# A fourth expert of fixed place, a fixed list of ranks, and another order of ScalarE's work in the middle norm of a two-layer diffusion step

## The chip, the cores and the metric

One Trainium2 chip, one core of it. The metric is the device time of one execution in microseconds (us), the median of several; all data are 32-bit floats. The engines are TensorE (PE), VectorE (DVE), ScalarE (ACT), GpSimd (POOL) and SyncE (SP), which here issues nearly all weight loads. Sixteen DMA engines move what SP, ACT and POOL issue.

## The reference

Two layers are run over 384 tokens: 128 of a context group and 256 of a sample group. Width is 1024.

```python
for l in range(2):
    h = x * (1 + sc1) + sh1                      # adaLN shift and scale of cond
    out = even_mixer(h) if l == 0 else hyena_mixer(h)
    x = layer_norm(ALPHA * x + g1 * out)
    h = x * (1 + sc2) + sh2
    y = moe_ffn(h)                               # router shared by both layers
    x = layer_norm(ALPHA * x + g2 * y)
```

`moe_ffn` scores 16 experts in 4 groups, takes the best group of each token and in it the best 2 experts, and sums `silu(t @ w_gate) * (t @ w_up) @ w_down` of both with their normalised weights. Gate and up matrices are 1024 x 512, the down matrix 512 x 1024, so each of the three is 2 MB, and an expert 6 MB. The even mixer is retention beside differential attention; the hyena mixer is a projection to 3072 channels (`hy_w_in`), a short convolution, a long one by DFT, and an output projection.

## The kernel before, in words

The program is written out by hand for each engine, with semaphores between them. Its stages are: modulation and projections (to about 200 us), mixer (to 277), output projection, norm and router (to 330), the expert stage of layer 0 (to about 595), the middle norm (to 636), the hyena mixer of layer 1 (to 869), its output projection and router (to 930), the expert stage of layer 1 (to 1218), and the last norm.

**Expert stage.** Each token has two of the 16 experts. DVE (`dve_moe`) finds them, counts tokens per expert, and gives every expert a run of blocks of 32 rows, at least one. The experts stand in places 0 to 15: experts 0, 1 and 2 (`FIRST = 3`) always have places 0, 1 and 2. The other 13 are ranked by their count (`square`, `rank`), and the list in `keep[:, K_RANK:]` says which rank goes to which place. Before the change `position_ranks()` gives [9, 8, 7, 10, 6, 5, 11, 4, 3, 12, 2, 1, 0] (rank 0 is the lightest). `table` holds the first block of each place, `order` the expert at each place.

PE turns the normalised activations back to token rows (six groups of transposes, L850, semaphore `htok_mm`), which ACT copies to `h_tok`. Blocks 0 and 1 are picked out of `h_tok` by a product (L870, `pick_mm`). For all others POOL (`pool_moe`) scatters the token rows to `slot_rows` in HBM with six indirect DMAs (L545, semaphore `scattered`, indices `idx`), waits for them, and then reads each block back, two blocks ahead (L557, `row_in0` and `row_in1`). PE (`pe_moe`) runs over the places and, in a loop, over the blocks of each: L885 is gate and up, L878 turns the next block's rows, L892 is down. ACT stores each block's result to `slot_rows` (L1331), for which it waits for `scattered` too. At the end POOL gathers both rows of every token (L585).

**Weight queue.** SP issues one matrix per DMA, in program order (`expert_matrix`, L478), and waits ahead of each until its room is free. There are 11 rooms of 2 MB. The gate and up matrices of a place take one of four pairs of rooms, (0, 1), (3, 4), (6, 7) or (9, 10), in turn; the down matrix takes room 2, 5 or 8 in turn. `expert_through(layer, p, j)` waits until the blocks of place p are through gate and up (j below 2) or through down (j = 2). So the down matrix of place p waits for place p - 3, gate and up for place p - 4. Rooms 9 and 10 lie over the activations `hT` and over `h_tok`: place 3 is the first to use them. Its gate waits for the transposes (`htok_mm`), its up matrix until `h_tok` has been read (`scattered`, `pick_mm`) and the first rows are back (`row_in0`). `load_moe` issues experts 0, 2 and 1 ahead of the sort, then waits for `table_rdy` and `order_rdy`, and then goes over places 3 to 15. After the stage of layer 0 SP goes on with the ada and hy_in matrices of layer 1.

**Middle norm.** For each of three tiles of 128 tokens ACT (`act_norm`) scales the first gathered row (L1103), DVE (`dve_norm`) adds the second (L1192, `combine`), forms the residual and its statistics (L1196 to L1200, `total`), ACT takes the root (L1107), DVE its reciprocal (L1204, `spread`), ACT writes the normalised tile (L1109), and PE turns it to channels (L664). PE also runs two ada products there (L623) and then the hyena projection (L951). DVE's order is combine 0, total 0, combine 1, spread 0, total 1, combine 2, spread 1, total 2, spread 2. POOL waits for the third tile and then issues the loads of the DFT tables and of the norm's rows (L1569 to L1572) and others.

Of the kernel before, what the change touches and what calls it, by code (L numbers as in the profile page):

```python
# [24 lines left out]
NT = 3  # L25
# [23 lines left out]
PAIR_SLOTS = [(0, 1), (3, 4), (6, 7), (9, 10)]  # L49
# [51 lines left out]
K_ID, K_TRI, K_ONE, K_KEYG, K_KEYE, K_WF, K_LEFT, K_J, K_RANK, K_BEFORE, K_FOLD, K_SLOT = 0, 128, 256, 384, 388, 404, 407, 408, 409, 422, 678, 694  # L101
K_N, K_ALL = 694, 694 + 2 * BLK

FIRST = 3
SORTED = NE - FIRST

M_RELF, M_RELB, M_MF, M_MB, M_XI, M_XB, M_RC, M_RS, M_DC, M_DS = (
# [2 lines left out]
DFT_N = 1280  # L110


def position_ranks():

    ranks, light, heavy = [0], 1, SORTED - 1
    while light <= heavy:
        for _ in range(2):
            if light <= heavy:
                ranks.append(light)
                light += 1  # L120
        if light <= heavy:
            ranks.append(heavy)
            heavy -= 1
    return ranks[::-1]


def constants():

    i = np.arange(P)
    keep = np.zeros((P, K_ALL))  # L130
# [8 lines left out]
    keep[:, K_WF + 2] = 2 / n_smp  # L139
    keep[:, K_LEFT] = P - 1 - i  # L140
    keep[:, K_J] = i
    keep[:, K_RANK:K_RANK + SORTED] = position_ranks()
    keep[:, K_FOLD:K_FOLD + NE] = (i[:, None] % 32 == np.arange(NE)[None, :])
    keep[:, K_SLOT:K_SLOT + 2 * BLK] = np.arange(2 * BLK)
    keep[:, K_BEFORE:K_BEFORE + NE * NE] = np.tril(np.ones((NE, NE)), -1).reshape(-1)
# [45 lines left out]
def trunk_program(nc, a, out):  # L191

    ctx = ExitStack()
    with ctx:
# [902 lines left out]
        def act_norm(act):  # L1097

            scale, shift = mod_cols(2)
            act_ada(act, 1, 1, bank[1])  # L1100
            for t in range(NT):
                act.wait_ge(gathered[t], 32)
                act.activation(ln_sum(1, t), ln_sum(1, t), ACT.Copy, scale=wsel[:, 0, t:t + 1]).then_inc(ln_first, 1)  # L1103

            def normal(t):
                act.wait_ge(ln_var, t + 1)
                act.activation(sd[:, t:t + 1], mv[:, t, 1:2], ACT.Sqrt, bias=eps_col, scale=1.0).then_inc(ln_sd, 1)  # L1107
                act.wait_ge(ln_rstd, t + 1)
                act.activation(x[:, t, :], ln_sum(1, t), ACT.Identity, bias=nmr[:, t:t + 1], scale=rstd[:, t:t + 1]).then_inc(x_rdy, 1)  # L1109

            def channels(t, half):
                g = 0 if t == 0 else 1
                act.wait_ge(xT_mm, KT + 2 * t + half + 1)
                for k in range(4 * half, 4 * half + 4):
                    last = act.activation(hT[:, k, t * P:(t + 1) * P], norm_place(t, k), ACT.Identity,
                                          bias=shift(k, g), scale=scale(k, g))
                last.then_inc(hT_act, 1)

            normal(0)
            normal(1)  # L1120
            act.wait_ge(modT_rdy, modulation_due(2))
            channels(0, 0)
            channels(0, 1)
            normal(2)
            channels(1, 0)
            channels(2, 0)
# [330 lines left out]
        def _(sp):  # L1457
# [22 lines left out]
            def load_moe(layer, first):  # L1480

                for e in (0, 2, 1):
                    if e == 2 and layer == 0:
                        sp.wait_ge(cT_mm, KT)
                        sp.wait_ge(out_done, 16 * OUT_DMAS)
                    if e == 2 and layer == 1:
                        sp.wait_ge(inv_dve, KT)
                        sp.wait_ge(lnrow_in, ROWS_DUE[2])
                    for j in range(3):
                        n = first + 3 * e + j  # L1490
                        if SLOT[n] == STAGING:
                            sp.wait_ge(modT_mm, (COLUMN_PAIRS.index((0, 4)) + 1, len(COLUMN_PAIRS))[layer])
                            sp.wait_ge(gate_out[2 * layer], 64)
                            sp.wait_ge(gate_out[2 * layer + 1], 64)
                        elif SLOT[n] < STAGING:
                            sp.wait_ge(*used(PREVIOUS[n]))
                        expert_matrix(sp, layer, e, first + 3 * e, j)
                sp.wait_ge(table_rdy, layer + 1)
                sp.wait_ge(order_rdy, layer + 1)

                for place in range(FIRST, NE):
                    e = sp.value_load(order[0:1, place:place + 1], min_val=FIRST, max_val=NE - 1)
                    for j in range(3):
                        if j == 2:
                            expert_through(layer, place - len(DOWN_SLOTS), 2)
                        elif place == len(PAIR_SLOTS) - 1:
                            if j == 0:
                                sp.wait_ge(htok_mm, 6 * (layer + 1))
                            else:
                                sp.wait_ge(scattered, 16 * 6 * (layer + 1))  # L1510
                                sp.wait_ge(pick_mm, layer + 1)
                                sp.wait_ge(MS[layer]["row_in0"], 32)
                        elif j == 0:
                            expert_through(layer, place - len(PAIR_SLOTS), 0)
                        expert_matrix(sp, layer, e, first + 3 * place, j)
# [484 lines left out]
```

## Time and profile before

| what | us |
|---|---|
| three runs | 1262.17, 1263.42, 1265.58 |
| their median | 1263.42 |
| the profiled execution | 1261.68 |
| its span, first to last instruction | 1260.0 |

The profile is of one execution. The span is what its page and its trace divide up; the execution's own time lies 1.68 us over it and 1.74 us under the median. PE is busy for 1001.1 us (79%), VectorE 416.3, ScalarE 235.3, GpSimd 190.4; the DMA engines move 344.60 MB, a mean of 273 GB/s. Of the chain that ended last 56% are PE's, 18% DMA, 12% VectorE's. In the slices that the page prints, a digit is the busy share in tenths. In a timeline the bracket at the end says how long the engine had been idle and what released it.

### The profile page before, as it was taken

Reading aid. Unit: us, or ns where it says so; the run is one execution under the profiler, and the core shown is the slowest. Engines: PE = TensorE matmul, PEld = TensorE weight load, DVE = VectorE, ACT = ScalarE, POOL = GpSimd, SP = SyncE. Lnnn points to the kernel's source line nnn. Section 1 sums busy time; section 2 is a strip of 40 time slices with the busy share of each in tenths; the row PEclk is TensorE's granted clock in tenths of the full one; section 3 lists DMA queues with packets and bytes.
Section 4 is the critical chain, followed back from the end, with each engine's and each line's share of the span. In section 5 each row is a group of like instructions: output and inputs, shape, how many; then the busy total and the mean of one; then the engine's idle time right before and its main releaser. Section 6 shows DMA issues by size and latency. Waiting matters only on the chain.

```text
span 1260.0 us, 23997 instructions
## 1 busy us (share of the span) xinstructions
PE 1001.1 (79%) x9435; PEld 555.0 (44%) x9435; DVE 416.3 (33%) x1146; ACT 235.3 (19%) x469; POOL 190.4 (15%) x383
## 2 busy tenths in 40 slices
PE   0899999789779886797399999898977999674830
PEld 0444446554435543454155554444443555342510
DVE  0220014875612121122443434544551222110207
ACT  0401002331411211211241111110141212110202
POOL 1200000200032221222120000001012222111231
PEclk9899999899789998999699998899978999887975
DMA  9985442867489999999995231342646769999973
GB/s 321 383 286 182 152 141 93 319 234 323 178 306 392 403 396 407 397 406 386 395 378 203 76 134 34 133 199 87 257 184 208 297 227 396 407 399 415 390 283 132
DMA packets 79884, 344.60 MB, mean 273 GB/s; under 512 B 9206, under 2 KB 9673, under 8 KB 67532
## 3 DMA queue, kind: packets, MB, share of 16 engines
q1 hardware_dynamic: 57108, 289.30, 59.5%
q0 software_dynamic: 14672, 43.36, 9.9%
q10 hardware_dynamic: 8040, 11.01, 2.6%
q8 instruction: 48, 0.79, 0.3%
q14 instruction: 16, 0.13, 0.0%
HBM read 320.02 MB, written 23.63 MB: 273 GB/s over the span
## 4 chain that ended last, share of the span: by engine, by line
PE 56%; DMA 18%; DVE 12%; ACT 4%; issue 3%; another core or an unknown queue 2%; SPq 2%; POOL 1%; POOLq 0%; ACTq 0%; DVEq 0%
PE bank L885 12%; PE bank L678 11%; PE bank L951 10%; DMA ring<-in_moe_w_up_dram 7%; PE bank L892 7%; PE bank L804 7%; DMA arena<-in_moe_w_down_dram 4%; DMA ring<-in_ada_w_dram 2%; DMA slot_rows<-arena,idx 2%; DMA ring<-in_moe_w_down_dram 2%; PE bank L623 1%; DMA arena<-slot_rows,idx 1%; SPq L1470 1%; PE bank L1025 1%
## 5 line engine op out<-in xcount | busy, mean ns | idle before, releaser
L885 PE MATMUL bank<-ring,arena 128*32 128x256 f32 x2304 | 143.5, 405 | 38.6 <-DMA ring<-in_moe_w_up_dram 37.1
L678 PE MATMUL bank<-ring,arena 128*128 128x512 f32 x336 | 144.9, 593 | 1.0 <-ACT arena L1085 1.0
L885 PE MATMUL bank<-arena 128*32 128x256 f32 x1984 | 116.0, 387 | 19.9 <-DMA arena<-in_moe_w_up_dram 19.9
L1437 DVE TENSOR_TENSOR arena<-arena,bank 128x64 f32<-128x64 f32 x136 | 27.4, 201 | 305.1 <-ACT arena L1323 305.1
L951 PE MATMUL bank<-arena,ring 128*128 128x384 f32 x384 | 124.6, 487 | 0.0
L885 PEld LDWEIGHTS bank<-ring,arena 128*32 128x32 f32 x2304 | 77.9, 117 | 98.7 <-issue 55.7
L892 PE MATMUL bank<-ring,arena 128*32 128x256 f32 x1536 | 95.5, 390 | 28.0 <-DVE arena L1439 24.6
L678 PEld LDWEIGHTS bank<-ring,arena 128*128 128x128 f32 x336 | 63.6, 190 | 80.5 <-issue 79.3
L951 PEld LDWEIGHTS bank<-arena,ring 128*128 128x128 f32 x384 | 72.7, 190 | 51.7 <-issue 1.6
L885 PEld LDWEIGHTS bank<-arena 128*32 128x32 f32 x1984 | 65.0, 112 | 66.2 <-issue 27.9
L804 PE MATMUL bank<-ring,arena 128*128 128x512 f32 x192 | 83.2, 593 | 1.3 <-DVE arena L1972 1.3
L623 PE MATMUL bank<-ring,small 128*32 128x256 f32 x768 | 52.7, 435 | 38.1 <-DMA ring<-in_ada_w_dram 38.1
L557 POOL DMA_DIRECT2D arena<-slot_rows x140 | 70.8, 506 | 70.9 <-POOL arena L567 43.1
L892 PEld LDWEIGHTS bank<-ring,arena 128*32 128x32 f32 x1536 | 46.2, 112 | 60.6 <-DVE arena L1439 34.2
L1454 DVE COPY arena<-bank 64x256 f32<-64x256 f32 x68 | 28.3, 417 | 101.0 <-PE bank L892 101.0
L1326 ACT ACTIVATE arena<-bank 64x256 f32<-64x256 f32 x68 | 25.9, 381 | 188.4 <-PE bank L892 188.4
L566 POOL TENSOR_TENSOR small<-small 128x1 f32<-128x1 f32 x66 | 12.4, 188 | 316.2 <-PE bank L878 306.3
L804 PEld LDWEIGHTS bank<-ring,arena 128*128 128x128 f32 x192 | 36.2, 190 | 45.7 <-issue 44.0
L1323 ACT ACTIVATE arena<-bank 128x128 f32<-128x128 f32 x68 | 18.8, 277 | 195.7 <-PE bank L885 187.5
L623 PEld LDWEIGHTS bank<-ring,small 128*32 128x32 f32 x768 | 27.5, 125 | 62.0 <-issue 50.3
L1323 ACT ACT_TABLE_LOAD x34 | 43.6, 1283 | 47.2 <-issue 47.2
L892 PE MATMUL bank<-arena 128*32 128x256 f32 x608 | 36.7, 382 | 11.6 <-DVE arena L1439 9.7
(342 smaller groups left out, 1062.1 us busy)
## 6 DMA issues: line engine op xcount, KB each, us to landing
ring<-in_ada_w_dram SPq DMA_DIRECT2D x24, 2048.0 KB, 17.9
ring<-in_moe_w_down_dram SPq DMA_DIRECT2D x22, 2048.0 KB, 27.4
ring<-in_moe_w_gate_dram SPq DMA_DIRECT2D x16, 2048.0 KB, 28.6
ring<-in_moe_w_up_dram SPq DMA_DIRECT2D x16, 2048.0 KB, 34.1
arena<-in_moe_w_gate_dram SPq DMA_DIRECT2D x16, 2048.0 KB, 34.5
arena<-in_moe_w_up_dram SPq DMA_DIRECT2D x16, 2048.0 KB, 39.9
arena<-in_moe_w_down_dram SPq DMA_DIRECT2D x10, 2048.0 KB, 39.3
ring<-in_ev_w_in_dram SPq DMA_DIRECT2D x7, 2048.0 KB, 14.8
```

The lines of the kernel that those rows point to most:

```text
L557: pool.dma_start(slot_ahead[odd][h * BLK:(h + 1) * BLK, :], slots[bass.ds(block * BLK, BLK), h * 512:(h + 1) * 512]).then_inc(S[f"row_in{o ...
L623: pe.matmul(b[32 * j:32 * j + 32, 0:HALF], condT[:, 2 * k:2 * k + 32], slot8(chunks[j // 2])[:, k, j % 2 * HALF:j % 2 * HALF + HALF], star ...
L678: last = pe.matmul(bank[3 * (c % 2) + t], hT[:, k, t * P:(t + 1) * P], slot8(n)[:, k, :], start=k == 0, stop=k == KT - 1)
L804: last = pe.matmul(bank[2 * t + half], src[:, k, t * P:(t + 1) * P], slot8(n0 + half)[:, k, :], start=k == 0, stop=k == KT - 1)
L885: last = pe.matmul(bank[1][q * BLK:(q + 1) * BLK, 0:HALF], slot_inT[:, k, :], both[:, :, k, q * P:(q + 1) * P], start=k == 0, stop=k == KT ...
L892: last = pe.matmul(bank[5][tile * BLK:(tile + 1) * BLK, 0:HALF], act_T[:, f, :], slot4(s + 2)[:, f, q * HALF:(q + 1) * HALF], start=f == 0 ...
L951: last = pe.matmul(bank[c % 3][:, 0:T], slot8(n)[:, k, (c % 4) * P:(c % 4 + 1) * P], hT[:, k, :], start=k == 0, stop=k == KT - 1)
L1025: last = pe.matmul(b[:, P:T], spec[:, comp, 1 + m, js], dft[:, o:o + 256], start=i == 0, stop=i == 3)
L1323: act.activation(silu_g, bank[1][:, 0:P].rearrange("p (r f) -> p f r", f=FT), ACT.Silu).then_inc(S["silu"], 1)
L1326: act.activation(slot_out[odd][:, HALF:2 * HALF], bank[5][2 * BLK:4 * BLK, 0:HALF], ACT.Copy).then_inc(S["evac_act"], 1)
L1437: dve.tensor_tensor(act_rows[:, two, :], silu_g[:, two, :], up, ALU.mult).then_inc(S["gated"], 1)
L1454: dve.tensor_copy(slot_out[odd][:, 0:HALF], bank[5][0:2 * BLK, 0:HALF]).then_inc(S["evac_dve"], 1)
```

## The change

`FIRST` becomes 4: expert 3 always stands at place 3, and 12 experts are ranked. `load_moe` issues the three matrices of expert 3 ahead of the loop over the ranked places: the gate behind `htok_mm` alone, ahead of `table_rdy`; then the up matrix behind the same semaphores as before; then the down matrix behind place 0's blocks; and only then it waits for `order_rdy`. The list of ranks is written down as twelve numbers. In `act_norm` the scaling of a tile's first row becomes `first_row(t)`, and the third of them stands behind `normal(0)`.

```diff
--- before.py
+++ after.py
@@ -101,7 +101,7 @@
 K_ID, K_TRI, K_ONE, K_KEYG, K_KEYE, K_WF, K_LEFT, K_J, K_RANK, K_BEFORE, K_FOLD, K_SLOT = 0, 128, 256, 384, 388, 404, 407, 408, 409, 422, 678, 694
 K_N, K_ALL = 694, 694 + 2 * BLK
 
-FIRST = 3
+FIRST = 4
 SORTED = NE - FIRST
 
 M_RELF, M_RELB, M_MF, M_MB, M_XI, M_XB, M_RC, M_RS, M_DC, M_DS = (
@@ -110,18 +110,7 @@
 DFT_N = 1280
 
 
-def position_ranks():
-
-    ranks, light, heavy = [0], 1, SORTED - 1
-    while light <= heavy:
-        for _ in range(2):
-            if light <= heavy:
-                ranks.append(light)
-                light += 1
-        if light <= heavy:
-            ranks.append(heavy)
-            heavy -= 1
-    return ranks[::-1]
+PLACE_RANKS = [9, 8, 5, 10, 7, 6, 4, 11, 1, 0, 2, 3]
 
 
 def constants():
@@ -139,7 +128,7 @@
     keep[:, K_WF + 2] = 2 / n_smp
     keep[:, K_LEFT] = P - 1 - i
     keep[:, K_J] = i
-    keep[:, K_RANK:K_RANK + SORTED] = position_ranks()
+    keep[:, K_RANK:K_RANK + SORTED] = PLACE_RANKS
     keep[:, K_FOLD:K_FOLD + NE] = (i[:, None] % 32 == np.arange(NE)[None, :])
     keep[:, K_SLOT:K_SLOT + 2 * BLK] = np.arange(2 * BLK)
     keep[:, K_BEFORE:K_BEFORE + NE * NE] = np.tril(np.ones((NE, NE)), -1).reshape(-1)
@@ -1098,7 +1087,8 @@
 
             scale, shift = mod_cols(2)
             act_ada(act, 1, 1, bank[1])
-            for t in range(NT):
+
+            def first_row(t):
                 act.wait_ge(gathered[t], 32)
                 act.activation(ln_sum(1, t), ln_sum(1, t), ACT.Copy, scale=wsel[:, 0, t:t + 1]).then_inc(ln_first, 1)
 
@@ -1116,7 +1106,10 @@
                                           bias=shift(k, g), scale=scale(k, g))
                 last.then_inc(hT_act, 1)
 
+            first_row(0)
+            first_row(1)
             normal(0)
+            first_row(2)
             normal(1)
             act.wait_ge(modT_rdy, modulation_due(2))
             channels(0, 0)
@@ -1495,7 +1488,15 @@
                         elif SLOT[n] < STAGING:
                             sp.wait_ge(*used(PREVIOUS[n]))
                         expert_matrix(sp, layer, e, first + 3 * e, j)
+                sp.wait_ge(htok_mm, 6 * (layer + 1))
+                expert_matrix(sp, layer, 3, first + 9, 0)
                 sp.wait_ge(table_rdy, layer + 1)
+                sp.wait_ge(scattered, 16 * 6 * (layer + 1))
+                sp.wait_ge(pick_mm, layer + 1)
+                sp.wait_ge(MS[layer]["row_in0"], 32)
+                expert_matrix(sp, layer, 3, first + 9, 1)
+                expert_through(layer, 0, 2)
+                expert_matrix(sp, layer, 3, first + 9, 2)
                 sp.wait_ge(order_rdy, layer + 1)
 
                 for place in range(FIRST, NE):
@@ -1503,13 +1504,6 @@
                     for j in range(3):
                         if j == 2:
                             expert_through(layer, place - len(DOWN_SLOTS), 2)
-                        elif place == len(PAIR_SLOTS) - 1:
-                            if j == 0:
-                                sp.wait_ge(htok_mm, 6 * (layer + 1))
-                            else:
-                                sp.wait_ge(scattered, 16 * 6 * (layer + 1))
-                                sp.wait_ge(pick_mm, layer + 1)
-                                sp.wait_ge(MS[layer]["row_in0"], 32)
                         elif j == 0:
                             expert_through(layer, place - len(PAIR_SLOTS), 0)
                         expert_matrix(sp, layer, e, first + 3 * place, j)
```

SP's queue in the expert stage of layer 0, from the last matrix of experts 0, 2 and 1 on. Before:

```order
L478 DMA ring<-in_moe_w_down_dram 128x4096 [waits gate_out1,gate_out0,modT_mm]
L1502 TENSOR_LOAD order [waits order_ready,table_ready]
L1502 ISA x2
L478 ISA [waits htok_mm]
L478 DMA arena<-in_moe_w_gate_dram 128x4096
L478 DMA arena<-in_moe_w_up_dram 128x4096 [waits row_in0_0,pick_mm,scattered]
L1474 TENSOR_LOAD table
L1474 ISA x2
L478 ISA [waits down_mm_0]
L478 DMA ring<-in_moe_w_down_dram 128x4096
```

And of the change:

```order
L467 DMA ring<-in_moe_w_down_dram 128x4096 [waits gate_out1,gate_out0,modT_mm]
L467 DMA arena<-in_moe_w_gate_dram 128x4096 [waits htok_mm]
L467 DMA arena<-in_moe_w_up_dram 128x4096 [waits pick_mm,row_in0_0,scattered,table_ready]
L1467 TENSOR_LOAD table
L1467 ISA x2
L467 DMA ring<-in_moe_w_down_dram 128x4096 [waits down_mm_0]
L1503 TENSOR_LOAD order [waits order_ready]
```

The gate has moved ahead of the table and the order, and the order is waited for behind the down matrix.

ACT in the middle norm, from the first scaling on. Before:

```order
L1103 ACTIVATE arena<-arena,small 128x1024 [waits gathered0]
L1103 ACTIVATE arena<-arena,small 128x1024 [waits gathered1]
L1103 ACTIVATE arena<-arena,small 128x1024 [waits gathered2]
L1107 ACT_TABLE_LOAD
L1107 ACTIVATE small<-small 128x1 [waits ln_var]
L1109 ACTIVATE x<-arena,small 128x1024 [waits ln_rstd]
L1107 ACTIVATE small<-small 128x1 [waits ln_var]
L1109 ACTIVATE x<-arena,small 128x1024 [waits ln_rstd]
```

And of the change:

```order
L1093 ACTIVATE arena<-arena,small 128x1024 [waits gathered0]
L1093 ACTIVATE arena<-arena,small 128x1024 [waits gathered1]
L1097 ACT_TABLE_LOAD
L1097 ACTIVATE small<-small 128x1 [waits ln_var]
L1099 ACTIVATE x<-arena,small 128x1024 [waits ln_rstd]
L1093 ACTIVATE arena<-arena,small 128x1024 [waits gathered2]
L1097 ACTIVATE small<-small 128x1 [waits ln_var]
L1099 ACTIVATE x<-arena,small 128x1024 [waits ln_rstd]
```

The table load, the first root and the first normalised tile now stand ahead of the wait for the third gather.

## Rows read from the trace of the kernel before

**Rows 1.** busy tenths in 40 slices of 31.5 us, DMA engines, from the page
```profile
DMA  9985442867489999999995231342646769999973
```

**Rows 2.** the chain that ended last: start us, us, what
```profile
1061.74 45.80 DMA ring<-in_moe_w_up_dram
```

**Rows 3.** stretches: us, busy of each engine, granted clock, DMA share, GB/s
```profile
332.00:345.00 13.00, 11.13 (x44) 7.37 (x42) 10.85 (x51) 4.96 (x6) 0.00 (x0) 0.72 0.00 0
347.00:350.50 3.50, 3.40 (x20) 0.68 (x12) 0.09 (x1) 0.04 (x1) 2.58 (x4) 0.63 1.10 356
...
357.00:361.40 4.40, 3.96 (x76) 2.25 (x72) 0.79 (x3) 0.38 (x1) 0.00 (x0) 1.00 0.89 360
367.50:592.00 224.50, 187.71 (x3101) 106.02 (x3100) 48.24 (x187) 40.90 (x78) 56.20 (x129) 0.95 1.01 396
968.00:983.00 15.00, 13.03 (x227) 7.51 (x229) 4.21 (x17) 3.06 (x7) 4.58 (x11) 1.00 0.14 37
1021.00:1035.00 14.00, 12.92 (x232) 7.47 (x228) 3.50 (x13) 2.98 (x6) 4.01 (x10) 1.00 0.19 49
1036.00:1210.00 174.00, 122.47 (x1972) 67.39 (x1968) 30.85 (x120) 25.99 (x50) 34.74 (x80) 0.89 1.01 400
```

**Rows 4.** SyncE's queue in time, around the fourth expert: start us, us, instruction
```profile
348.43 0.35 SPq L478 DMA_DIRECT2D arena<-in_moe_w_gate_dram  x1
365.95 0.34 SPq L478 DMA_DIRECT2D arena<-in_moe_w_up_dram  x1
```

**Rows 5.** GpSimd in time, the row scatter of layer 0 [idle before <- releaser]
```profile
345.21 1.02 POOL L545 DMA_INDIRECT slot_rows<-arena,idx  x1 [69.57 <-DVE idx L1412]
...
351.64 0.96 POOL L545 DMA_INDIRECT slot_rows<-arena,idx  x1 [0.31 <-issue]
363.14 2.09 POOL L557 DMA_DIRECT2D arena<-slot_rows  x4 [10.53 <-DMA slot_rows<-arena,idx]
```

**Rows 6.** DMA queues from 350.5 to 357: packets, MB, share
```profile
q1 hardware_dynamic: 115, 1.88, 74.3%
q0 software_dynamic: 111, 0.43, 16.5%
```

**Rows 7.** TensorE at the first rows read back, both layers; a stretch's clock
```profile
366.94 0.66 PE L878 MATMUL bank<-keep,arena 64*128 64x64 f32 x4 [4.18 <-POOL arena L567]
...
960.31 0.66 PE L878 MATMUL bank<-keep,arena 64*128 64x64 f32 x4 [7.33 <-POOL arena L567]
960.90 3.42 PE L892 MATMUL bank<-ring,arena 128*32 128x256 f32 x32
...
969.06 1.93 PE L892 MATMUL bank<-ring,arena 128*32 128x256 f32 x32 [0.89 <-DVE arena L1439]
...
956.00:960.00 4.00, 0.00 (x0) 0.00 (x0) 0.82 (x4) 0.28 (x1) 2.63 (x6) 0.64 0.44 100
```

**Rows 8.** SyncE's queue in time, layer 1, down matrices of places 5 and 6
```profile
1034.38 0.33 SPq L478 DMA_DIRECT2D arena<-in_moe_w_down_dram  x1
...
1047.02 0.33 SPq L478 DMA_DIRECT2D ring<-in_moe_w_down_dram  x1
```

**Rows 9.** all engines in time, the middle norm and what follows
```profile
622.42 1.28 ACT L1107 ACT_TABLE_LOAD   x1
...
624.11 0.17 DVE L1204 RECIPROCAL small<-small 128x1 f32<-128x1 f32 x1 [3.22 <-ACT small L1107]
...
636.39 0.59 POOL L1569 DMA_DIRECT2D arena<-in_c_dft_dram  x1 [25.25 <-ACT x L1109]
...
642.82 3.49 PE L951 MATMUL bank<-arena,ring 128*128 128x384 f32 x10
```

**Rows 10.** DMA queues: q1 from 606.1 to 636, then q0 and q1 from 640.4 to 649.5
```profile
q1 hardware_dynamic: 4249, 8.57, 77.2%
...
q0 software_dynamic: 710, 1.97, 59.1%
q1 hardware_dynamic: 718, 1.45, 44.7%
```

## Prediction

> **What bounds the kernel now.** I read the 40 slices of the page first, then the chain that ended last, then busy time by stretch around the two expert stages, then single instructions and each DMA queue's bytes there. The slices show the DMA engines at nine tenths in slices 12 to 20 and 33 to 37 (counted from 0, 31.5 us each): these are the two expert stages, the first with the loads that follow it [rows 1]. The chain agrees: a long link there is a wait for an expert matrix that had been issued 46 us before it landed, so the queue was deep and the DMA engines were the limit [rows 2]. Look next at where they are not full. From 332 to 345 they move nothing. From 347 to 361.4 they are full or nearly so, and this is where the row scatter lies. From 367.5 to 592 they are full at 396 GB/s. In the second expert stage they have two holes, at 968 to 983 and 1021 to 1035, and are full again from 1036 to 1210 [rows 3]. So a microsecond saved ahead of 367 in the first expert stage is kept to the end of it. In the second, TensorE sets the time up to the end of place 2's seven blocks at 1034, and the DMA engines after it.
>
> **Gate matrix ahead of the scatter.** Now the fourth gate is issued at 348.43 and the up matrix after it at 365.95 [rows 4]. The gate has to know the sort's answer and so starts just when POOL issues the scatter: six indirect DMAs, 345.21 to 351.64, waited for until 363.14 [rows 5]. Six times 128 rows of 4 KB are 3.15 MB. While the gate flows, its queue moves 1.88 MB against 0.43 MB of the scatter [rows 6]. After the change the gate waits only for the transposes of the token rows, which end at about 336, when the DMA engines stand still [rows 3]. Its 2.1 MB take some 5.5 us and are through before 345. They cost nothing: their cover is that idle stretch, and if it were gone they would be back where they are now.
>
> What the scatter gains: its bytes begin at about 347, and the engines then carry 3.15 MB in place of 5.25 MB. At the 360 GB/s that they show with the scatter alone (357 to 361.4), it ends at 355.7, at 396 GB/s at 355.0, where it now ends at 361.4 [rows 3]. This is 5.7 to 6.4 us. The bare bytes of the gate at 396 GB/s are 5.3 us, the lower end. The upper end is 8.4: the last of the six is issued at 351.64 [rows 5], and its own 0.52 MB take 1.3 us at 396 GB/s, so nothing ends before 353.0. I take **6.3 us** in each layer, near what the two rates give. The Trainium skill (DMA: Bandwidth & Descriptors, section "Anatomy of one DMA — SWDGE (gpsimd) path") gives about 2.0 us and the bytes at 436 GB/s for one such DMA. An estimate by that page has the scatter landed 9.2 us after its first issue, at 354.4, a gain of 8.1 us, by which the sum would be some 3 us lower; the trace shows 360 and 396 GB/s, so I stay with the rows.
>
> *First expert stage.* The up matrix waits for the scatter and for the first rows read back; it goes out 6.3 us sooner, at about 359.6. All that follows is one full queue until 636, so the whole stage ends 6.3 us sooner. TensorE, which waits 4.18 us for rows at 366.94 [rows 7], has slack there. Term: **-6.3**.
>
> *Second expert stage.* Up to 1034 TensorE counts. At 960.31 it has waited 7.33 us for rows; then the next 32 products of the down matrix take 3.42 us where those at 969.06 take 1.93, since the granted clock had gone down in the wait, 0.64 from 956 to 960 (between the levels of 1.2 and 2.4 GHz) [rows 7]. Rows come 6.3 us sooner, a wait of 1.0 us is left, and the 1.5 us of the lower clock go too: 7.8 us. If the clock falls all the same, 6.3.
>
> **Fixed expert, fixed ranks.** By the reference's own routing of its inputs, expert 3 has 4 blocks in layer 0 and 3 in layer 1. Blocks per place were, in layer 0, 1 1 3 2 2 2 4 1 1 5 1 1 6 1 1 1, and become 1 1 3 4 2 2 1 5 2 1 1 6 1 1 1 1. In layer 1, 5 1 7 2 1 1 3 1 1 3 1 1 4 1 1 1 become 5 1 7 3 2 1 1 3 1 1 1 4 1 1 1 1. Bytes are the same, so only an emptied queue can cost. SP issues in order, and the place to look is the down matrix of place 6, which waits until place 3 is done. In layer 1 place 5's down is issued at 1034.38 and place 6's at 1047.02, 12.6 us later for two blocks, so a block is 6.32 us [rows 8]. With three blocks it is 19.0 us. Between them three matrices flow; 31 matrices take 177 us to the end (1034.4 to about 1212), 5.7 each, so the queue is empty after 17.1. Term: **+1.9**. In layer 0 place 3 ends at about 385.2 + 4 x 6.4 = 410.8, and the queue holds nine matrices of 5.8 us from 360.8, until 413 at least: nothing. The heaviest places (5 blocks, 6 blocks) are followed by 9 matrices that need no slot of theirs, over 50 us against 39 us: nothing. The vector engine's seven small operations over 13 x 13 become 12 x 12; I count them at nothing. The order list is now waited for behind the down matrix of place 3, long after it is written: nothing.
>
> **Middle norm.** VectorE stands 3.22 us before the first reciprocal because ScalarE scales the third tile's rows, loads the root's table (1.28 us) and only then takes the first root [rows 9]. With the root ahead of the third scaling this wait goes; what is late next is the third gather, which has arrived by then. So the three normalised tiles come 3.2 us sooner. But the DMA engines are full here. TensorE's next long piece starts at 642.82 and needs the first hy_in matrix. From 606.1 on, four ada matrices and this one must pass, 10.49 MB; at 636 8.57 MB have, and the rest lands at about 641 [rows 10]. So even in the best case only 1.4 us are won. And POOL's own loads (DFT tables and so on) are issued when the last tile is ready, at 636.39 [rows 9]; from 640.4 on they move 1.97 MB, and the matrices' queue moves only 1.45 MB from 640.4 to 649.5 [rows 10]. When they begin 3.2 us sooner, at 637.2, the hy_in matrix still lacks 1.46 MB: the same 9.1 us, so it lands at about 646.3, and TensorE starts 3.5 us later than now. Bounds -1.4 and +4; I take **+3.5**, since the row is for these very loads. After it come TensorE's own long products, without gaps, and the delay stays.
>
> **Sum:** -6.3 + 3.5 - 7.8 + 1.9 = **-8.7 us**. The profiled execution took 1261.68 us, of which the span is 1260.0; it becomes 1253.0. It stood 1.74 us below the median of the runs, 1263.42, so for the median I say **1254.7**.
>
> **The rivals.**
> 1. *The norm's gain isn't eaten.* If POOL's loads share more evenly with the matrices or the hy_in matrix lands before they begin, the term is -1.4 in place of +3.5: 1249.8. For it: a chain that clearly waits on ScalarE. Against it: the queue's bytes. Chance 0.24.
> 2. *The scatter's landing is its own.* It is one mechanism with its place at 351 to 362: six DMAs whose descriptors software writes, to scattered rows in HBM, could need their 11 us with nothing beside them. Then both stages keep their start, and the norm's +3.5 and the empty queue's +1.9 stand alone: 1268.8. It decides the sign where the scatter gains under 2.7 us a layer, since two layers must cover the other 5.4. For it: the scatter's queue crawled at 0.43 MB in 6.5 us. Against it: once the gate was through, it moved at 360 GB/s. Chance 0.06.
> 3. *The scatter gains about half,* 3 us a layer, since its writes spread badly: -3 + 3.5 - 3 + 1.9, or 1262.8, no change. Chance 0.10.
> 4. *Place 3's longer stay costs more:* blocks at the lower clock, about 8.2 us as from 960.90 to 969.06 [rows 7], make the hole at place 6 in layer 1 7.4 us in place of 1.9: 1260.2. Against it: TensorE works without a gap there. Chance 0.05.
>
> The forecast has 0.55.
>
> **How the numbers follow.** About 0.3%, 3.8 us, is what a measurement of this kernel can tell from no change. Low end: the upper bounds together, -8.4 - 1.4 - 8.8 + 1.9 (8.8 is the whole row wait and the clock's 1.5), are -16.7, so 1247. High end: 1260, which takes in the lower bounds (-5.3 + 4 - 5.3 + 1.9, or 1258.7) and all but reaches rival 4. Rivals 2 and 3 lie outside, 0.16. Faster by over 0.3% (under 1259.6): the forecast, rival 1 and a part of rival 4, 0.82. Within 0.3%: 0.11. Slower: 0.07.
>
> **What would show it.** In the new profile: the fourth gate issued near 336 and 928; POOL's wait for the scatter down from 10.5 us to about 4.5; the up matrix issued near 359.6; the row wait in layer 1 near 1 us and the 3.42 us piece at 1.9; a short hole in layer 1 near 1045; VectorE's 3.22 us wait gone, yet a wait of TensorE for a hy_in matrix ahead of its 384-column products, with POOL's loads beside it. I am wrong if POOL's wait for the scatter stays above 8 us, if the DMA share has holes in layer 0's stage, or if those products start straight after the last ada product.

## The result and the profile after

| kernel | runs | median, us | ratio to the kernel before, 95% interval |
|---|---|---|---|
| before, beside the next | 4 | 1264.5 | |
| changed | 4 | 1250.08 (1246.18 to 1251.53) | 0.9888 [0.9868, 0.9908] |
| changed, once more (e9) | 5 | 1247.72 | 0.9873 [0.9857, 0.9889] |

The change makes the kernel 1.1 to 1.3% faster, about 14 to 16 us. The profiled execution has a span of 1248.7 us where it was 1260.0: 11.3 us less. The medians differ by 14.4, since the profiled execution before lay 2.8 us under its median of four and the one after 0.3 over its own. I had said 1254.7, from 1247 to 1260.

In the slices of the page, slices 10 and 11 (counted from 0, 31.2 us each) read 7 and 7 where they read 4 and 8 [rows 1]: transfers have moved from the second into the first. The two full stretches are where they were:

```profile
DMA  9994432768779999999995231333655869999963
```

SyncE's queue (start, length, instruction) shows the gate of expert 3 at 336.18, where it was at 348.43 [rows 4]. The up matrix goes out at 361.38, 4.6 us sooner:

```profile
336.18 0.33 SPq L467 DMA_DIRECT2D arena<-in_moe_w_gate_dram  x1
361.38 0.33 SPq L467 DMA_DIRECT2D arena<-in_moe_w_up_dram  x1
```

GpSimd issues the scatter 0.4 us later than before and waits for it 5.37 us in place of 10.53 [rows 5]:

```profile
345.65 1.02 POOL L534 DMA_INDIRECT slot_rows<-arena,idx  x1 [69.54 <-DVE idx L1405]
...
352.08 0.96 POOL L534 DMA_INDIRECT slot_rows<-arena,idx  x1 [0.30 <-issue]
358.41 2.09 POOL L546 DMA_DIRECT2D arena<-slot_rows  x4 [5.37 <-DMA slot_rows<-arena,idx]
```

Busy time by stretch answers to [rows 3] (columns as there). The gate flows from 336 to 345 where nothing flowed. The scatter has the DMA engines for itself at 349 GB/s. From 362.5 to 590 they are full at 395 GB/s. Near 1037 there is the short hole that was expected behind place 3, and after it they are full:

```profile
336.00:345.00 9.00, 7.55 (x28) 4.10 (x26) 7.39 (x35) 1.61 (x2) 0.00 (x0) 0.81 0.61 233
347.00:356.00 9.00, 7.15 (x108) 3.34 (x100) 1.81 (x9) 2.75 (x4) 4.82 (x5) 1.00 0.89 349
362.50:590.00 227.50, 185.80 (x3104) 105.43 (x3104) 47.11 (x182) 40.94 (x78) 56.19 (x129) 0.95 1.01 395
968.00:983.00 15.00, 13.38 (x235) 7.71 (x237) 4.21 (x17) 2.74 (x6) 4.83 (x12) 1.00 0.80 304
1021.00:1037.00 16.00, 14.91 (x269) 8.66 (x264) 3.50 (x13) 2.98 (x6) 3.78 (x9) 1.00 0.96 365
1037.00:1041.00 4.00, 3.46 (x64) 2.02 (x60) 1.54 (x6) 0.66 (x2) 1.74 (x4) 1.00 0.91 328
```

In layer 1 TensorE waited 7.33 us for the first rows and then ran 32 products in 3.42 us [rows 7]. Now its timeline has no wait there and the products take 1.93 us:

```profile
945.20 3.64 PE L874 MATMUL bank<-ring,arena 128*32 128x256 f32 x64
948.93 0.43 PE L867 MATMUL bank<-keep,arena 64*128 64x64 f32 x4
949.77 1.93 PE L881 MATMUL bank<-ring,arena 128*32 128x256 f32 x32 [0.41 <-DVE arena L1432]
...
956.08 1.93 PE L881 MATMUL bank<-ring,arena 128*32 128x256 f32 x32 [0.54 <-DVE arena L1432]
```

Place 6's down matrix is issued 18.95 us after place 5's, by the three blocks of place 3, where it was 12.64 us [rows 8]:

```profile
1021.45 0.34 SPq L467 DMA_DIRECT2D arena<-in_moe_w_down_dram  x1
...
1040.40 0.33 SPq L467 DMA_DIRECT2D ring<-in_moe_w_down_dram  x1
```

In the middle norm VectorE's reciprocal has no wait in front, and the long products start at 638.89, where they started at 642.82 [rows 9]. They don't wait for the hy_in matrix:

```profile
617.54 1.28 ACT L1097 ACT_TABLE_LOAD   x1
...
619.02 0.29 ACT L1097 ACTIVATE small<-small 128x1 f32<-128x1 f32 x1 [0.20 <-DVE small L1193]
620.19 0.16 DVE L1197 RECIPROCAL small<-small 128x1 f32<-128x1 f32 x1
...
632.47 0.59 POOL L1563 DMA_DIRECT2D arena<-in_c_dft_dram  x1 [22.07 <-ACT x L1099]
...
638.89 10.59 PE L940 MATMUL bank<-arena,ring 128*128 128x384 f32 x32
```

And one thing that I had not counted is at the end of the first expert stage. In the kernel before, TensorE waited 0.94 us for the last expert and ran the gate and up of its block in 3.66 us:

```profile
586.56 3.66 PE L885 MATMUL bank<-arena 128*32 128x256 f32 x64 [0.94 <-DMA arena<-in_moe_w_up_dram]
...
592.35 1.93 PE L892 MATMUL bank<-ring,arena 128*32 128x256 f32 x32 [1.73 <-DMA ring<-in_moe_w_down_dram]
```

Now it stands 10.39 us before the last expert, and then runs the gate and up of its block in 5.91 us, at a granted clock of 0.61:

```profile
571.43 1.93 PE L881 MATMUL bank<-arena 128*32 128x256 f32 x32 [1.72 <-DMA arena<-in_moe_w_down_dram]
583.75 5.91 PE L874 MATMUL bank<-arena 128*32 128x256 f32 x64 [10.39 <-DMA arena<-in_moe_w_up_dram]
...
590.61 1.93 PE L881 MATMUL bank<-ring,arena 128*32 128x256 f32 x32 [0.55 <-DVE arena L1432]
```

Busy time by stretch, the wait and then the block:

```profile
575.00:583.70 8.70, 0.00 (x0) 0.00 (x0) 0.00 (x0) 1.28 (x1) 0.08 (x1) 0.68 1.00 394
583.70:589.70 6.00, 5.95 (x65) 2.79 (x66) 0.00 (x0) 0.00 (x0) 0.00 (x0) 0.61 1.01 408
```

**Four stretches of the span.** The traces of all runs are compared by the starts of five instructions: the first scatter DMA of layer 0 (S0), the first gather DMA (G0), the first of the 384-column products (H), and the scatter and gather of layer 1 (S1, G1). Each number is a difference of two starts in a timeline.

| kernel | POOL's waits for the scatter, layers 0 and 1 | S0 to G0 | G0 to H | H to S1 | S1 to G1 | span |
|---|---|---|---|---|---|---|
| before | 10.53, 11.25 | 258.7 | 38.9 | 295.1 | 284.5 | 1260.0 |
| changed | 5.37, 4.07 | 257.5 | 35.7 | 294.9 | 277.0 | 1248.7 |
| e1 late gate | 10.28, 11.47 | 261.4 | 35.7 | 294.9 | 287.5 | 1262.8 |
| e2 norm only | 11.01, 11.01 | 260.3 | 42.1 | 300.4 | 283.5 | 1268.8 |
| e3 old norm | 5.47, 4.04 | 258.0 | 38.8 | 294.9 | 277.0 | 1250.9 |
| e4 heavy at 12 | 5.57, 3.93 | 255.6 | 41.5 | 295.8 | 276.9 | 1251.1 |
| e5 norm, loads held | 10.56, 11.08 | 259.5 | 37.5 | 295.0 | 284.4 | 1261.1 |
| e6 heavy at 12, loads held | 5.63, 4.47 | 257.7 | 36.3 | 295.0 | 277.1 | 1250.3 |
| e7 heavy at 12, old norm | 4.88, 4.04 | 253.4 | 37.3 | 294.9 | 276.9 | 1245.7 |
| e8 order only | 10.31, 10.72 | 264.0 | 38.9 | 293.5 | 286.2 | 1266.4 |
| e9 changed again | 5.18, 4.10 | 259.8 | 34.1 | 295.0 | 277.9 | 1251.4 |
| e10 as e7 | 5.30, 4.06 | 253.8 | 38.1 | 291.7 | 276.6 | 1243.6 |
| e11 as e6 | 5.17, 4.04 | 256.8 | 37.1 | 292.2 | 277.2 | 1247.7 |

So the change's 11.3 us are 1.2 in layer 0's expert stage, 3.2 in the middle norm, 7.5 in layer 1's expert stage, and small shifts. Kernels that are alike in a stretch show how far it repeats: S0 to G0 within 4.3 us (253.4 to 257.7 in the five with the heaviest expert at place 12) and within 2.3 us for the changed order (257.5 to 259.8), S1 to G1 within 1.3 us (e1 and e8).

### The profile page after: what moved, and what is told of

Its sections match the earlier page's. It is cut to its first block, busy times and chain, and to the rows that moved or that the text cites. A ratio compares the mean times of both kernels' runs of the same rounds, so it can differ in the third digit from the quotient of the medians.

```text
span 1248.7 us, 23981 instructions
## 1 busy us (share of the span) xinstructions
PE 998.2 (80%) x9435; PEld 555.2 (44%) x9435; DVE 415.8 (33%) x1146; ACT 235.6 (19%) x469; POOL 190.3 (15%) x383
## 3 DMA queue, kind: packets, MB, share of 16 engines
q10 hardware_dynamic: 8040, 11.01, 2.5%
## 4 chain that ended last, share of the span: by engine, by line
PE 60%; DMA 18%; DVE 13%; ACT 3%; issue 3%; SPq 2%; POOL 1%; ACTq 0%; POOLq 0%; DVEq 0%
DMA arena<-in_moe_w_up_dram 14%; PE bank L874 14%; PE bank L667 12%; PE bank L940 10%; PE bank L881 7%; PE bank L793 7%; DMA ring<-in_ada_w_dram 2%; PE bank L612 1%; SPq L1463 1%; PE bank L1038 1%; PE bank L1014 1%; DMA arena<-slot_rows,idx 1%; ACT arena L1316 1%; DVE arena L1432 1%; DVE arena L1430 1%
## 5 line engine op out<-in xcount | busy, mean ns | idle before, releaser
L874 PE MATMUL bank<-arena 128*32 128x256 f32 x2752 | 171.8, 406 | 55.8 <-DMA arena<-in_moe_w_up_dram 55.8
L874 PEld LDWEIGHTS bank<-arena 128*32 128x32 f32 x2752 | 93.6, 117 | 127.6 <-issue 77.6
L874 PE MATMUL bank<-ring,arena 128*32 128x256 f32 x1536 | 88.6, 383 | 8.0 <-DMA ring<-in_moe_w_up_dram 7.0
L881 PE MATMUL bank<-ring,arena 128*32 128x256 f32 x1248 | 75.4, 382 | 22.4 <-DVE arena L1432 19.5
L874 PEld LDWEIGHTS bank<-ring,arena 128*32 128x32 f32 x1536 | 49.4, 111 | 42.7 <-issue 11.6
L881 PE MATMUL bank<-arena 128*32 128x256 f32 x896 | 54.2, 382 | 16.4 <-DVE arena L1432 14.7
L881 PEld LDWEIGHTS bank<-ring,arena 128*32 128x32 f32 x1248 | 36.9, 109 | 47.5 <-DVE arena L1432 27.6
```

The source lines that it names most:

```text
L874: last = pe.matmul(bank[1][q * BLK:(q + 1) * BLK, 0:HALF], slot_inT[:, k, :], both[:, :, k, q * P:(q + 1) * P], start=k == 0, stop=k == KT ...
L881: last = pe.matmul(bank[5][tile * BLK:(tile + 1) * BLK, 0:HALF], act_T[:, f, :], slot4(s + 2)[:, f, q * HALF:(q + 1) * HALF], start=f == 0 ...
```

## The experiments

**e1, the gate late again.** In the changed kernel the gate of expert 3 is put behind the sort, as all gates of place 3 were before.

```diff
                 sp.wait_ge(htok_mm, 6 * (layer + 1))
+                sp.wait_ge(table_rdy, layer + 1)
+                sp.wait_ge(order_rdy, layer + 1)
                 expert_matrix(sp, layer, 3, first + 9, 0)
-                sp.wait_ge(table_rdy, layer + 1)
                 sp.wait_ge(scattered, 16 * 6 * (layer + 1))
```

> The changed kernel with one thing put back: the gate matrix of expert 3 waits for the table and the order again, so it flows beside the row scatter. Theory A (the gate's bytes are what made the scatter late): GpSimd's wait for the scatter goes back from 5.4 and 4.1 us to 10.5 and 11.2 us, the up matrix of layer 0 goes out 4.6 us later, the row wait of 7.3 us in layer 1 and the slow 3.4 us piece after it come back; some 4 + 8.8 = 11 to 13 us in all are lost and the time is near 1262. Theory B (the gain is the new order's and the norm's): it stays within 2 us of 1250.

Measured: 1262.28 us, ratio 0.9997 [0.998, 1.0014]. The whole gain is gone. GpSimd's timeline has the old wait in layer 0:

```profile
363.03 2.09 POOL L546 DMA_DIRECT2D arena<-slot_rows  x4 [10.28 <-DMA slot_rows<-arena,idx]
```

and TensorE's has both the wait and the slow piece in layer 1:

```profile
960.03 0.66 PE L867 MATMUL bank<-keep,arena 64*128 64x64 f32 x4 [7.61 <-POOL arena L556]
960.62 3.47 PE L881 MATMUL bank<-ring,arena 128*32 128x256 f32 x32
```

Theory A holds: the bytes of the gate make the scatter late. Layer 1's stage loses 10.5 us against the changed kernel, layer 0's 3.9.

**e2, the norm's order alone.** The kernel before, with `first_row`, `normal` in the changed kernel's order and nothing else.

```diff
-            for t in range(NT):
+            def first_row(t):
...
+            first_row(0)
+            first_row(1)
             normal(0)
+            first_row(2)
             normal(1)
```

> The kernel before with only the middle norm's new order on ScalarE. Theory A (GpSimd's loads that start with the last tile then hold back the first hy_in matrix, which in the changed kernel was saved only because all weights were 4 us ahead): TensorE's 384-column products wait for the hy_in matrix and start at 646, not 642.8; about 3.5 us slower, 1268. Theory B (the matrix is there early enough, the 3.2 us of VectorE's wait are simply won): they start at 639.6 and the time is 1261.3. Between them, if the matrix lands at its old time near 641.4: 1263.

Measured: 1267.7 us, ratio 1.0038 [1.0019, 1.0056]: slower by 5 us. In the timeline GpSimd's loads are issued from 634.63 on, TensorE waits for the hy_in matrix, and its first 32 products take 13.14 us, where they took 10.59 in the kernel before:

```profile
634.63 0.59 POOL L1573 DMA_DIRECT2D arena<-in_c_dft_dram  x1 [22.07 <-ACT x L1110]
...
647.47 13.14 PE L951 MATMUL bank<-arena,ring 128*128 128x384 f32 x32 [3.76 <-DMA ring<-in_hy_w_in_dram]
```

By stretch (columns as in [rows 3]), the granted clock in those products is 0.80, between the levels of 1.2 and 2.4 GHz, and 1.00 in the next ones:

```profile
647.50:660.60 13.10, 13.10 (x34) 7.42 (x34) 1.48 (x4) 0.67 (x1) 0.00 (x0) 0.80 1.04 374
661.00:675.00 14.00, 14.00 (x44) 8.02 (x43) 7.25 (x19) 3.47 (x5) 0.00 (x0) 1.00 0.73 261
```

So theory A holds, and the lower clock adds 2.5 us to the 3.2 us of later start. This trace's span is 8.8 us longer than that of the kernel before. Another 2.8 us of it lie far behind the norm: from 832.46 to 865.76 the granted clock was 0.88, where it was 1.00 in the same stretch of the kernel before (826.51 to 857.02).

**e3, the norm's old order in the changed kernel.** The reverse of e2's diff.

> The changed kernel with the middle norm's old order on ScalarE. By the trace VectorE's wait of 3.2 us comes back and nothing else moves: the products start 3.2 us later, at 642.1, and the time is 1253.3. Rival (the gathers or the weights set the end of this stage): no difference, 1250.

Measured: 1251.97 us, ratio 0.9917 [0.9892, 0.9942], and H is 38.8 us after G0 in place of 35.7. In the changed kernel the norm's order gives its full 3.2 us in the trace. The medians differ by 2 to 4 us. The interval of the ratio overlaps the first one of the changed kernel (to 0.9908) and lies only just above the second (to 0.9889), so the medians alone hardly separate them.

**e4, the heaviest expert at place 12.** Ranks 11 and 1 change places.

```diff
-PLACE_RANKS = [9, 8, 5, 10, 7, 6, 4, 11, 1, 0, 2, 3]
+PLACE_RANKS = [9, 8, 5, 10, 7, 6, 4, 1, 11, 0, 2, 3]
```

> The changed kernel with the heaviest ranked expert at place 12 and the ninth-lightest rank list otherwise as it is (ranks 11 and 1 swapped between places 11 and 12). Theory A (the blocks' row traffic shares the DMA engines with the weights, so blocks done late leave the last matrices more room; and TensorE, busy up to the end, runs the last block at full clock): the last matrices of layer 0 land 2 us sooner, the last block's gate and up take 3.7 us in place of 5.9, both stages end 1.5 to 3 us sooner, 1246. Theory B (bytes are bytes, order is free once the queue is full): 1250. If the down matrix of place 15, which waits for place 12, comes late instead: up to 3 us slower, 1253.

Measured: 1253.3 us, ratio 0.9926 [0.9898, 0.9954]: not faster than the changed kernel, where theory A had it faster. But its trace holds the half of theory A on TensorE and shows what ate it. TensorE waits 0.83 us for the last expert and runs its gate and up in 3.66 us, and the gather starts 255.6 us after the scatter. The other half, that the last matrices land 2 us sooner, isn't in this trace: the last up matrix landed 237.8 us after the scatter's first issue, as in the changed kernel. Behind the gather TensorE then waits 5.53 us for the hy_in matrix:

```profile
581.51 3.66 PE L874 MATMUL bank<-arena 128*32 128x256 f32 x64 [0.83 <-DMA arena<-in_moe_w_up_dram]
...
587.20 1.93 PE L881 MATMUL bank<-ring,arena 128*32 128x256 f32 x32 [1.64 <-DMA ring<-in_moe_w_down_dram]
...
640.40 12.83 PE L940 MATMUL bank<-arena,ring 128*128 128x384 f32 x32 [5.53 <-DMA ring<-in_hy_w_in_dram]
```

Neither theory had this: the collision of e2 is back as soon as the gather comes sooner. Layer 1's stage is the same as in the changed kernel (276.9 against 277.0), so there the place of the heaviest expert is free.

**e5, the norm's order with GpSimd's loads held back.** e2, and the three small loads go first, the large ones only when the hy_in matrix has landed. (`dft_in` is then waited for in two steps.)

```diff
-            pool.dma_start(dft, a["c_dft"]).then_inc(dft_in, 16)
             pool.dma_start(feat, a["c_feat"]).then_inc(dft_in, 16)
+            pool.dma_start(w1, a["hy_ffn_w1"][0]).then_inc(dft_in, 16)
+            pool.dma_start(w2, a["hy_ffn_w2"][0]).then_inc(dft_in, 16)
+            pool.wait_ge(*full(chunk_at("hy_in", 0, 0)))
+            pool.wait_ge(dft_in, 16 * 3)
+            pool.dma_start(dft, a["c_dft"]).then_inc(dft_in, 16)
...
-            pool.dma_start(w1, a["hy_ffn_w1"][0]).then_inc(dft_in, 16)
-            pool.dma_start(w2, a["hy_ffn_w2"][0]).then_inc(dft_in, 16)
```

> The kernel before with the middle norm's new order and GpSimd's large loads (DFT tables, norm rows, windows) held back until the first hy_in matrix has landed; the three small ones go first. If those loads are what made the norm's new order slower by itself (TensorE waited 3.8 us for the matrix and then ran 13.1 us at a lower clock where it takes 10.6), the wait falls to 0 to 1 us, the products start near 641 and the time is 1.5 us under the kernel before, 1261. Rival (the matrix is late because the weights' own queue is): the wait stays over 3 us and the time near 1267.

Measured: 1261.97 us, ratio 0.9993 [0.9975, 1.0011], against 1.0038 for e2. TensorE's wait falls to 0.41 us, and the products run at full clock again:

```profile
644.11 10.56 PE L951 MATMUL bank<-arena,ring 128*128 128x384 f32 x32 [0.41 <-DMA ring<-in_hy_w_in_dram]
```

H is 37.5 us after G0, 1.4 less than in the kernel before: it is the bound that the prediction had named for a matrix that lands at its old time. That GpSimd's loads hold the matrix back is shown.

**e6, e4 with the loads held back.**

> The changed kernel with the heaviest ranked expert at place 12 and with GpSimd's large loads held back until the first hy_in matrix has landed. With the heaviest expert at place 12 alone the gather of layer 0 began 4.3 us sooner than in the changed kernel, 2 of them beyond its earlier start, but TensorE then waited 5.5 us for the hy_in matrix and ran at a lower clock for 2.2 us. If both come from GpSimd's loads, the wait goes and this is the fastest: span 1244 to 1246, 4 us under the changed kernel. Rival (weights are late on their own): 1251 again.

Measured: 1247.2 us, ratio 0.9868 [0.9851, 0.9885]. TensorE's wait for the matrix falls to 0.54 us (G0 to H 36.3 in place of 41.5 us), and the median is 6 us under e4's. The span that was expected, 1244 to 1246, wasn't met: it is 1250.3, since the gather came 257.7 us after the scatter and not 255.6.

**e7, e4 with the norm's old order.**

> The changed kernel with the heaviest ranked expert at place 12 and the middle norm's old order on ScalarE. GpSimd's loads then begin 3.2 us later, after the hy_in matrix, so TensorE doesn't wait: products 38.9 us after the first gather, as in the kernel before, where with the new norm they were 41.5 us after it; 1249 to 1250. Rival (TensorE waits for the matrix all the same): 1253.

Measured: 1247.55 us, ratio 0.9878 [0.9857, 0.9898]. No wait either; the gather to H takes 37.3 us:

```profile
636.00 10.59 PE L940 MATMUL bank<-arena,ring 128*128 128x384 f32 x32
```

So with the heaviest expert at place 12 the new order of the norm costs 4.2 us in this stretch (41.5 against 37.3), or wins 1.0 with the loads held back (36.3, e6), and at place 11 it is worth 3.2 us.

**e8, the fixed expert and the ranks alone.** e1 with the norm's old order: neither the gate nor the norm of the change.

> The kernel before with the fixed fourth expert and the new list of ranks alone: gate behind the sort, norm in the old order. Theory A (the order itself costs: with the heaviest expert at place 11 TensorE waits 10 us for the last expert, runs its block at the low clock and ends the stage of layer 0 some 2 us later; in layer 1 the hole at place 6 costs 1 to 2 us): 3 us slower than before, 1265.5, gather of layer 0 261 us after the first scatter where it was 259 to 260. Theory B (the order is free): 1262.5.

Measured: 1265.53 us, ratio 1.0016 [1.0001, 1.0031]: slower by some 2 us. In TensorE's timeline the last expert of layer 0 is waited for, and its block is slow:

```profile
590.12 6.33 PE L874 MATMUL bank<-arena 128*32 128x256 f32 x64 [10.64 <-DMA arena<-in_moe_w_up_dram]
...
597.39 1.93 PE L881 MATMUL bank<-ring,arena 128*32 128x256 f32 x32 [0.55 <-DVE arena L1428]
```

Layer 1's stage takes 286.2 us, 2.1 more than the mean of the three kernels with the old order (284.5, 283.5, 284.4). Theory A holds, with the larger share in layer 0: 264.0 against 258.7 to 260.3. e1 has the same code in both expert stages and gives 261.4 and 287.5, so the order's cost lies between 1.9 and 4.5 us in layer 0 and between 2.1 and 3.4 in layer 1, against the means of the three.

**e9, e10, e11, the three best on one chip.** The changed kernel, e7's and e6's once more.

> The changed kernel once more, as the measure for the next one on the same chip: 1250, 0.9888 of the kernel before.

> Heaviest ranked expert at place 12 and the old order of the middle norm, on the same chip as the changed kernel. If the one look at the traces holds (gather of layer 0 253 to 256 us after the first scatter in place of 257.5, products 37 to 39 us after it in place of 35.7, layer 1 the same): 1 to 3 us under the changed kernel. If the gather's 4 us were the scatter's chance that day: equal to it.

> Heaviest ranked expert at place 12, the new order of the middle norm, large loads held back. The stage from the gather to the products was 36.3 us against 37.3 with the old norm, so 1 us under the kernel beside it at best; equal to it within what these runs can tell.

Measured: 1247.72, 1247.96 and 1249.39 us, ratios 0.9873 [0.9857, 0.9889], 0.9884 [0.9866, 0.9903] and 0.9881 [0.9865, 0.9897]. No version is shown to beat the changed kernel. The heaviest expert at place 12 does bring the gather forward again (253.8 and 256.8 against 259.8 us), and G0 to H gives most of it back (38.1 and 37.1 against 34.1). e10's products again wait a little for the hy_in matrix:

```profile
637.64 10.56 PE L940 MATMUL bank<-arena,ring 128*128 128x384 f32 x32 [0.91 <-DMA ring<-in_hy_w_in_dram]
```

## Why the prediction was right, and where it was not

**The gate ahead of the scatter: right in kind and near in size.** Predicted 6.3 us off the scatter in each layer. The wait fell by 5.2 us in layer 0, just under the lower end of 5.3 that I had from the gate's bare bytes at 396 GB/s, and by 7.2 us in layer 1. The up matrix of layer 0 left 5.0 us sooner counted from the scatter's first issue (20.74 to 15.73 us). The rates of 360 and 396 GB/s were a little high: alone, the scatter had 349 GB/s. The estimate by the Trainium skill (DMA: Bandwidth & Descriptors, section "Anatomy of one DMA — SWDGE (gpsimd) path"), landed 9.2 us after the first issue, would have been 354.9 on the new clock of events. The last of the six landed at 357.82, 12.2 us after the first issue: the trace doesn't agree with the estimate for six such DMAs in a row. Rival 2, a scatter with a landing time of its own, is refuted by e1.

**First expert stage, -6.3 and nothing for the order: the step that failed most.** Measured 1.2 us, and 1.1 the other way when the same kernel was profiled again. Single traces of this leg say little, but kernels that are alike in it can be averaged. S0 to G0 takes 259.5 us with the old order and the late gate (before, e2, e5), 262.7 with the new order and the late gate (e1, e8), and 258.5 with both new (changed, e3, e9). So the early gate is worth some 4 us here, and the order costs some 3, which I had counted at nothing because no transfer waits for a room. No transfer did, and the DMA engines stayed full. With the heaviest expert at place 12 in place of 11 the leg is 3 us shorter (255.4, the mean of five).

Where the gain was lost can be followed, from the scatter's first issue on. The up matrix of expert 3 left 5.0 us sooner than before, the last up matrix landed 3.2 us sooner (237.8 for 241.0), the last down matrix 3.1 us sooner (243.9 for 247.0), and the gather began 1.2 us sooner. The first loss, 1.8 us, is in the transfers. Between the issue of expert 3's up matrix and the landing of the last one, the weights' queue (q1) moved about as much as before, but the two queues of the blocks' rows (q0 and q10) moved 8.76 MB where it had been 8.00. Before, then of the change:

```profile
q1 hardware_dynamic: 5410, 78.94, 90.4%
q0 software_dynamic: 2017, 4.12, 5.1%
q10 hardware_dynamic: 2838, 3.88, 4.9%
...
q1 hardware_dynamic: 5378, 78.42, 89.4%
q0 software_dynamic: 2184, 4.69, 5.8%
q10 hardware_dynamic: 2976, 4.07, 5.2%
```

This holds for all traces. In the five with the heaviest expert at place 11 the rows' queues moved 8.7 to 8.8 MB in this time and it lasted 223.0 us in the mean (222.1 to 224.1). In the eight with it at place 12 they moved 7.9 to 8.1 MB and it lasted 221.3 (220.1 to 223.3). So more rows pass ahead of the last matrices, most likely because TensorE has long been through all other blocks by then. The second loss is in TensorE. After 10 us without work it runs the last block at a lower clock, 5.91 us for 3.66, so its down products begin 1.0 us after their matrix landed (590.61 and 589.59), where they began 0.1 us after it in the kernel before. The wait itself costs nothing, since the matrix comes when it comes. The last 0.9 us, from these products to the gather, I can't place. "All that follows is one full queue until 636, so the whole stage ends 6.3 us sooner" is thus the sentence that was wrong: the weights behind the stage did come 4.7 us sooner, as the first ada product shows (601.43 in place of 606.12 us), but a full queue carries the rows too, and the stage ends with a block of TensorE and its rows, not with a weight.

**The middle norm, +3.5: wrong sign in the changed kernel, right mechanism in the wrong place.** In the kernel before this very change costs what was predicted: G0 to H 42.1 in place of 38.9 us, or 3.2 later, and 2.5 more for the clock that no term had (e2). That GpSimd's loads do it is shown by e5. What failed is the meeting point. I had added the terms as if they left the distance between the weights and the gather as it was. In the kernel before, the last ada matrix ahead of the hy_in matrix landed 31.3 us after G0, in the changed one 28.1, because the order of the places holds the gather back and the weights much less. So the hy_in matrix landed at 636.75, when GpSimd's loads, issued from 632.47 on, had moved nothing until 636.4, and 2.1 us before the products began; the norm won its full 3.2 us. The early gate has no part in this. e1 and e2 both have the late gate and the norm's new order and differ only in the fixed expert and the ranks, and G0 to H is 35.7 us in e1 and 42.1 in e2; that all weights came 4 us sooner, as e2's expectation has it, isn't the reason. e4 shows the same from the other side: with the heaviest expert at place 12 and the early gate the last ada matrix landed 31.3 us after G0 again, and TensorE waits 5.53 us.

**Second expert stage, -7.8: too small.** By e8 and e3 the early gate is worth 9.2 us, by e1 and the changed kernel 10.5. I had left 1.0 us of TensorE's wait; the wait went to zero, and with it the clock's part. Counted from the scatter's first issue, the second set of down products after it starts at 22.28 us where it started at 31.11, 8.8 less, which was my upper bound. The rest of the gap between 8.8 and 9.2 is within the leg's spread, the 10.5 isn't quite.

**The hole at place 6, +1.9: right in its place, near in size.** Place 3's three blocks took 18.95 us (19.0 said), and the order costs 2.1 us in layer 1 by e8 and 3.4 by e1. The hole itself is about 1 us: place 6's down matrix landed 7.3 us after the matrix ahead of it, where its neighbours landed 6.0 to 6.5 us apart. What the rest of the order's cost in layer 1 is was not traced. It isn't the place of the heaviest expert (e4).

**The sum.** Said -8.7, with terms of -6.3, +3.5, -7.8 and +1.9. The trace has -11.3: -1.2, -3.2, and -7.5 for the last two together. The two terms with the largest errors, of 5 and 7 us, had opposite signs. That the time came out inside the range owes as much to this luck as to the parts that were right. The outcome is the one that rival 1 describes, the norm's gain isn't eaten because the hy_in matrix is in by the time the loads flow, but it doesn't say what would bring the matrix in, and its -1.4 was -3.2.

**Left open.** Why TensorE's clock was higher in part of the hyena mixer in e10 and e11. Their stretch from H to S1 is 3 us shorter than in nine others, and in the 20 us from 140 us after H the granted clock was 1.00 and 0.91, where it was 0.81 to 0.83 in the kernel before, the changed one and e9. And that the rows' bytes are what makes the last matrices late in layer 0: they fit in amount (0.76 MB are 1.9 us at 399 GB/s, by an estimate), but no run changes them by themselves, and e4 and the changed kernel, taken alone, differ by 0.5 us only in this time.

## What to carry to other kernels

Here a weight load beside a scatter on which everything waits cost about its own transfer time again (5.2 and 7.2 us of waiting for 5.3 us of bytes), although nothing waited for the weight: look for an idle stretch just ahead, and fix what is loaded there so that the load needs no answer from the program. When two parts of a change move two streams that meet later (here the weights and the activations), their terms don't add: work out where they meet with both moved. And a full DMA queue doesn't make the order of work free: look at what else has to pass through it before the last matrix, and at what the compute engine has left to do when that matrix lands.

## What the hardware showed that I had not expected

- Two queues didn't share the DMA engines in one fixed way. While the gate flowed beside the scatter to HBM, the weights' queue moved 1.88 MB and the scatter's 0.43 [rows 6]. While GpSimd's loads from HBM flowed, they moved 1.97 MB and the weights' queue 1.45 [rows 10]. Which one yields was different in the two cases; what decides it no run tests.
- The last of the six scatter DMAs landed 5.7 us after its issue in layer 0 (352.08 to 357.82), with nothing beside it and although the DMA engines moved only 25 GB/s from 356 to 357 and 8 in the next microsecond. In layer 1 it was 4.5 us.
- After waits of 3.8 and 5.5 us TensorE ran 32 products of 384 columns in 13.14 and 12.83 us in place of 10.59 (granted 0.80 in the first). After 7.3 us, 32 products of 256 columns took 3.42 us in place of 1.93. In the expert stages of six traces (before, changed, e1, e4, e6, e9) a block's gate and up took 4.9 to 6.5 us in place of 3.66 after each wait of 2.3 to 11.1 us. So such a wait was followed by 1.3 to 2.9 us of slower work.
